# A two-block transformer kernel on one core: the gate and up products of both feed-forwards computed as 2x2 blocks with seven products in place of eight

## The chip, the cores and the metric

The kernel runs on 1 core of one Trainium2 chip. The time is that of one execution on the device, in microseconds (us); lower is better. Engines are named as in the profile: PE is TensorE (matmuls), PEld its weight loads, DVE is VectorE, ACT is ScalarE, POOL is GpSimd, SP issues most DMAs.

## The reference

Two transformer blocks follow each other on 512 tokens of width 1024. The change touches only the feed-forward of each block, and of it only the gate and the up product:

```python
# first block
hffn = modulate(rmsnorm(x, g_norm2[l]), shift2, scale2)
a, u = jnp.split(jnp.einsum('bsd,df->bsf', hffn, w_ffn_in[l]), 2, axis=-1)
x = x + gate2[:, None, :] * jnp.einsum('bsf,fd->bsd', jax.nn.silu(a) * u, w_ffn_out[l])
...
# second block
h = rmsnorm_2(x, norm_ffn[l])
x = x + (jax.nn.silu(h @ w_ffn_gate[l]) * (h @ w_ffn_up[l])) @ w_ffn_down[l]
```

The model width is 1024 (KT = 8 slices of 128), the feed-forward width 2816 (FT = 22 tiles of 128), in float32 throughout. All that stands ahead of the feed-forwards (adaptive modulation, stick-breaking attention, retention, sparse attention, gated linear attention, output projections) is computed as before.

## The kernel before

Activations lie transposed: a tile has 128 features on the partitions and the 512 tokens along the row. A float32 product is made of three passes in the type float32r: every operand is split into a high part (a float32r copy) and a low part (what the copy lost), and the product is high x high, low x high and high x low. So each 128x128 piece of a weight costs three matmuls of 512 columns, each with its own weight load:

```python
T.matmul(ps, wh, xh, start=j["first"] and k == 0, stop=False)   # L1438
pe.wait_ge("w_lo_" + j["lo"], j["low"])
T.matmul(ps, wl, xh, start=False, stop=False)                    # L1440
low_done(pe, j["x"], j["x0"] + k)
t = T.matmul(ps, wh, xl, start=False, stop=j["stop"] and last)  # L1443
```

**Jobs.** The work of TensorE is a list of jobs. A job multiplies one half of a weight block (1024 inputs x 128 outputs) with 512 tokens: 8 slices x 3 = 24 matmuls into one PSUM bank. SP loads a block (1 MB, 1024 x 256 weights) into one of three staging buffers `STG`; a buffer may be filled again when both halves of its block are split. ACT makes the high part `WH` (L2135), DVE or POOL the low part `WL` (L1721 on DVE, L2472 and L2473 on POOL, two halves), in a ring of three of 1024 columns. Job n+2's weights are prepared ahead of job n (`prepare(what + lead)`). In both feed-forwards the low parts are made on DVE.

**Feed-forward.** `ffn(tag, ...)` is run with tag "a" and "b" for the two blocks. The 22 tiles are done in two lots (FA = 12, then 10), each lot first its gate and up jobs, two gate and two up tiles in turn, and then its share of the down product. A gate product is read out of PSUM by ACT with Silu in block a (L2320); in block b, DVE multiplies it with the row `RT` of norm factors (L1882), ACT applies Silu (L2323) and POOL multiplies with `RT` (L2521). An up product is multiplied with the gate's tile by DVE (L1891); then ACT makes the high part (L2109) and DVE the low part (L1698) of the result, which the down product reads. The first three jobs of block a are interleaved (`trio`), since their input tiles come one by one from the norm.

**Order.** The program of all engines is planned in Python: `Plan.emit` writes each operation into one list, and every engine executes its own part of that list strictly in that order, waiting on semaphores. Background work (generators in `fore`) is slipped in at `slot()` after each slice of a job. PSUM has eight banks in four rings: G (0, 1, 2) for jobs, Z (3, 4), C (5, 6) and O (7) for everything else. During the gate and up jobs of block a, the setup of a bias table for the second block (`setup2`) runs in the background; its copies are DMAs that POOL issues (L2510, L2515).

Of the kernel before, what the change touches and what calls it, by code (L numbers as in the profile page):

```python
# [76 lines left out]

class Plan:
# [4 lines left out]
    RINGS = {"G": (0, 1, 2), "Z": (3, 4), "C": (5, 6), "O": (7,)}  # L83

    def __init__(self):
# [7 lines left out]
        self.rate, self.credit, self.ahead = 0.0, 0.0, 0  # L93

# [24 lines left out]
    def split(self, what, k, lo):  # L119

        self.hi[what, k] = len(self.hi) + 1
        self.n_lo[lo] += 1
        self.lo[what, k] = (lo, self.n_lo[lo])

# [68 lines left out]
    def prep(self, n):  # L193
# [4 lines left out]
        for b in range(j["b"], j["b"] + j.get("loads", 3)):  # L198
            self.load(b)
        if j["ada"] is not None:  # L200
            j["steps"] = self.ada(j["ada"], j["b"])
            self.side.append(j["steps"])
            return
        self.parts(n)

    def parts(self, n):

        j = self.jobs[n]
        j["no"] = self.counts.get("split", 0)
# [3 lines left out]
        if j["last"] and "row" not in j:  # L213
            self.blocks[j["b"]]["done"] = ("w_lo_" + j["lo"], j["low"])

    def ada(self, a, b):
# [4 lines left out]
        self.blocks[b]["done"] = ("ada", 2 * (a + 1))  # L221
# [14 lines left out]
    def run(self):  # L236
        for what, rate in self.entries:
            if rate is None:
                what()
                continue  # L240
# [9 lines left out]
def make_plan():  # L250
# [358 lines left out]
    def setup2():  # L609
        emit("bias_load")  # L610
        for _ in range(24):
# [7 lines left out]
        for hh in range(8):  # L619
            for _ in range(20):  # L620
                yield
            emit("bias_copy", hh)

    def norm2():
# [11 lines left out]
        p.fore.append(setup2())  # L636
    do(norm2)

    def ffn(tag, x, wa, wu, u0, wd, lo):
        held = []  # L640

        def au_job(which, t, key, trio):
            def fn(n):
# [3 lines left out]
                elif trio == 0:  # L647
                    for m in range(n, n + 3):
                        take("G", ("gemm", m, 0), 0)
                    for k in range(6):  # L650
                        for m in range(n, n + 3):
                            emit("k", m, 0, k)
                    for m in range(n, n + 3):
                        for k in range(6, KT):
                            emit("k", m, 0, k)
                        p.gemms += 1
# [16 lines left out]
        def down_job(lot, f, x0, first, stop):  # L673
            def fn(n):
                key = ("down", tag, lot, f)
                if first:
                    take("G", key, 0)
# [12 lines left out]

        for lot, (f0, nf) in enumerate(((0, FA), (FA, FT - FA))):
            do(lambda lot=lot: p.mark(("ffn", tag, lot)))
            for f2 in range(nf // 2):
                for which, w, c0 in (("a", wa, 0), ("u", wu, u0)):
                    b = p.block(w, c0 + (f0 + 2 * f2) * P)
                    for half in range(2):
# [3 lines left out]
                        p.job(b, half, au_job(which, f0 + t, (("f" + tag, lot), t), trio), x=x, lo=lo)  # L700
            stage(1.5)
            do(p.finish)
            for f2 in range(4):
                for x0 in (0, nf // 2):
                    b = p.block(wd, f2 * 256, k0=f0 + x0, kn=nf // 2)
                    for half in range(2):
                        p.job(b, half, down_job(lot, 2 * f2 + half, x0, x0 == 0, x0 > 0), x=("f" + tag, lot),
                              x0=x0, n=nf // 2, first=x0 == 0, stop=x0 > 0, lo=lo)
# [322 lines left out]
    def factors4():  # L1031
# [6 lines left out]
        p.known.add("r4")  # L1038

# [22 lines left out]
kv_even v_st a_gsq a_gate p_gate v_mn p_al v_ag a_ae v_as av a_silu p_silu a_y a_r5 v_y p_y  # L1062
# [15 lines left out]
def program(nc, a, out, scratch):  # L1078
    p = make_plan()
    nth, bank, jobs, of, marks = p.nth, p.bank, p.jobs, p.of, p.marks  # L1080
    by_no = {j["no"]: j for j in jobs if j["ada"] is None}
# [5 lines left out]
    with base:  # L1087
# [4 lines left out]
        WH = [sb(f"wh{i}", [P, 1024], F32R) for i in range(3)]  # L1092
        WL = [sb(f"wl{i}", [P, 1024], F32R) for i in range(3)]
# [24 lines left out]
        rt3 = cell(4)  # L1118
# [38 lines left out]
        with ExitStack() as ph:  # L1157
            fHa = sb("fHa", [P, FA, S], F32R, ctx=ph)
            fLa = sb("fLa", [P, FA, S], F32R, ctx=ph)
            one_hot, few = sb("one_hot", [P, 640], ctx=ph), sb("few", [P, 8], ctx=ph)  # L1160
            brow = sb("brow", [P, 640], ctx=ph)
        with ExitStack() as ph:
# [24 lines left out]
        with ExitStack() as ph:  # L1187
            h2H = sb("h2H", [P, KT, S], F32R, ctx=ph)
            h2L = sb("h2L", [P, KT, S], F32R, ctx=ph)
            fHb = sb("fHb", [P, FA - KT, S], F32R, ctx=ph)  # L1190
            fLb = sb("fLb", [P, FA - KT, S], F32R, ctx=ph)
# [29 lines left out]
        def weights(j):  # L1221

            i = j["no"] % 3
            if "row" in j:
                one = lambda x: x[:, 0:768].rearrange("p (k c) -> p k c", k=1)
                return one(ROW[j["row"] % 3]), one(WH[i]), one(WL[i])
# [9 lines left out]
            hi = WH[i][:, 0:kk * ww].rearrange("p (k c) -> p k c", k=kk)  # L1236
            return src, hi, WL[i][:, 0:kk * ww].rearrange("p (k c) -> p k c", k=kk)
# [1375 lines left out]
```

## Time and profile before

| what | value |
|---|---|
| median of 3 runs | 1879.16 us (1879.11 to 1880.97) |
| profiled execution, its own time | 1879.4 us |
| span in the profile (first to last instruction) | 1877.6 us |
| mean granted clock of TensorE | 0.995 of full speed |
| PE busy | 1840.6 us (98%) in 8444 matmuls |
| PEld, DVE, ACT, POOL busy | 1430.2, 833.7, 681.1, 570.3 us |
| gate and up of block a: lot 0, lot 1 | 843.1 to 981.1 us, 1048.3 to 1160.3 us |
| down of block a: lot 0, lot 1 | 981.1 to 1048.3 us, 1160.3 to 1216.3 us |
| gate and up, lot 1 of block b | 1697.5 to 1809.5 us |

The span lies 1.8 us below the execution's own time. The mean duration of a matmul in the views contains the latency through the array, and matmuls overlap; what one costs in a stream is the distance between two starts. A weight load overlaps the matmul before it. The stretches are read from where the operands of L1438 change their names (`hH` is the input of gate and up, `fHa` that of down).

### The profile page before, as it was taken

What the parts mean: (1) busy time and instruction counts of PE and PEld (TensorE: products, weight loads), DVE (VectorE), ACT (ScalarE), POOL (GpSimd) and SP (SyncE); (2) the same over time, 40 slices, a digit from 0 to 9 for tenths busy, and PEclk for the clock granted to TensorE, in tenths of its full rate; (3) what the DMA queues carried; (4) which work ended last, traced back from release to release, by engine and by line L of the source; (5) the groups of instructions that cost most, each with busy time, mean ns of one, the idle gap of its engine ahead of it and who ended that gap; (6) DMA issues with size and microseconds to landing.
All of it is one profiled execution on the core that took longest, in us unless ns stands there. A gap on an engine that the chain in (4) does not pass through costs nothing.

```text
span 1877.6 us, 20958 instructions
## 1 busy us (share of the span) xinstructions
PE 1840.6 (98%) x8444; PEld 1430.2 (76%) x8444; DVE 833.7 (44%) x1234; ACT 681.1 (36%) x1004; POOL 570.3 (30%) x437
## 2 busy tenths in 40 slices
PE   5999999999999999999999999999999999999997
PEld 3777778878777777877888888777776788888886
DVE  6676551434251303334333333548777644334433
ACT  4555552223232323333322222535455532222222
POOL 4633344646365534421000000144556211001100
PEclk9999999999999999999999999999999999999999
DMA  7422212535443223323423232423221222233221
GB/s 287 145 68 69 68 60 95 194 135 174 140 135 112 68 68 99 125 90 96 142 68 105 97 97 63 115 90 95 75 90 57 68 90 90 85 105 103 82 73 70
DMA packets 158850, 191.84 MB, mean 102 GB/s; under 512 B 10345, under 2 KB 141689, under 8 KB 158370
## 3 DMA queue, kind: packets, MB, share of 16 engines
q1 hardware_dynamic: 156898, 181.77, 29.6%
q0 software_dynamic: 1104, 5.24, 1.0%
q10 hardware_dynamic: 752, 3.49, 0.5%
q8 instruction: 67, 1.10, 0.3%
q14 instruction: 29, 0.24, 0.0%
HBM read 188.37 MB, written 4.72 MB: 103 GB/s over the span
## 4 chain that ended last, share of the span: by engine, by line
PE 93%; DVE 5%; ACT 2%; issue 1%; DMA 0%; DVEq 0%; SPq 0%; ACTq 0%
PE bank L1438 28%; PE bank L1443 27%; PE bank L1440 27%; PE bank L1518 2%; PE bank L1452 2%; DVE stg L1730 1%; PE bank L1468 1%; PE bank L1488 1%; PE bank L1504 1%; DVE left L1760 1%; PE bank L1667 1%; PE bank L1646 1%; PE bank L1654 0%; DVE small L1734 0%; DMA X<-in_x_t 0%
## 5 line engine op out<-in xcount | busy, mean ns | idle before, releaser
L1438 PE MATMUL bank<-hH,wh 128*128 128x512 f32 x1392 | 569.0, 409 | 3.3 <-ACT hH L2109 3.0
L1443 PE MATMUL bank<-hL,wh 128*128 128x512 f32 x1392 | 551.0, 396 | 0.0
L1440 PE MATMUL bank<-hH,wl 128*128 128x512 f32 x1392 | 550.9, 396 | 0.0
L2472 POOL TENSOR_TENSOR wl<-stg,wh 128x512 fp32r<-128x512 f32 x150 | 202.9, 1353 | 766.7 <-ACT wh L2135 766.5
L2135 ACT ACTIVATE wh<-stg 128x1024 fp32r<-128x1024 f32 (+2 forms) x302 | 300.3, 996 | 260.2 <-PE bank L1443 260.0
L1438 PEld LDWEIGHTS bank<-hH,wh 128*128 128x128 f32 x1392 | 262.1, 188 | 81.7 <-issue 23.3
L1443 PEld LDWEIGHTS bank<-hL,wh 128*128 128x128 f32 x1392 | 262.0, 188 | 63.7 <-DVE hL L1874 0.5
L1440 PEld LDWEIGHTS bank<-hH,wl 128*128 128x128 f32 x1392 | 262.3, 188 | 59.1 <-issue 2.6
L1721 DVE TENSOR_TENSOR wl<-stg,wh 128x1024 fp32r<-128x1024 f32 (+2 forms) x152 | 170.7, 1125 | 216.2 <-ACT wh L2135 215.7
L2473 POOL TENSOR_TENSOR wl<-stg,wh 128x512 fp32r<-128x512 f32 x150 | 204.3, 1362 | 0.0
L1438 PE MATMUL bank<-h2H,wh 128*128 128x512 f32 x352 | 139.6, 397 | 0.0
L1440 PE MATMUL bank<-h2H,wl 128*128 128x512 f32 x352 | 139.2, 395 | 0.0
L1443 PE MATMUL bank<-h2L,wh 128*128 128x512 f32 x352 | 139.2, 395 | 0.0
L1730 DVE CUSTOM_DVE_ANT_0 stg<-stg,cb,col 128x1024 f32<-128x1024 f32 x48 | 83.6, 1775 | 82.1 <-DMA stg<-in_w_ada_t 82.1
L2521 POOL TENSOR_TENSOR tmps<-tmps,SQ 128x512 f32<-128x512 f32 x22 | 28.5, 1297 | 291.2 <-ACT tmps L2323 291.2
L1440 PEld LDWEIGHTS bank<-h2H,wl 128*128 128x128 f32 x352 | 66.2, 188 | 16.2 <-issue 0.2
L1438 PEld LDWEIGHTS bank<-h2H,wh 128*128 128x128 f32 x352 | 66.2, 188 | 16.1 <-issue 0.2
L1443 PEld LDWEIGHTS bank<-h2L,wh 128*128 128x128 f32 x352 | 66.2, 188 | 15.9
L1891 DVE TENSOR_TENSOR tmps<-bank,tmps 128x512 f32<-128x512 f32 x44 | 30.4, 692 | 94.5 <-PE bank L1443 94.5
L1438 PE MATMUL bank<-fHa,wh 128*128 128x512 f32 x176 | 69.6, 396 | 0.0
L1440 PE MATMUL bank<-fHa,wl 128*128 128x512 f32 x176 | 69.6, 396 | 0.0
L1443 PE MATMUL bank<-fLa,wh 128*128 128x512 f32 x176 | 69.6, 396 | 0.0
(304 smaller groups left out, 2287.7 us busy)
## 6 DMA issues: line engine op xcount, KB each, us to landing
stg<-in_w_in SPq DMA_DIRECT2D x54, 1024.0 KB, 5.1
stg<-in_w_ada_t SPq DMA_DIRECT2D x48, 512.0 KB, 4.4
stg<-in_w_ffn_in SPq DMA_DIRECT2D x22, 1024.0 KB, 5.1
stg<-in_w_ffn_gate SPq DMA_DIRECT2D x11, 1024.0 KB, 5.3
stg<-in_w_ffn_up SPq DMA_DIRECT2D x11, 1024.0 KB, 5.2
stg<-in_w_proj_ret SPq DMA_DIRECT2D x8, 1024.0 KB, 5.1
stg<-in_w_out SPq DMA_DIRECT2D x8, 1024.0 KB, 5.1
stg<-in_w_ffn_out SPq DMA_DIRECT2D x8, 768.0 KB, 4.3
```

Source lines behind the costliest of these rows:

```text
L1438: T.matmul(ps, wh, xh, start=j["first"] and k == 0, stop=False)
L1440: T.matmul(ps, wl, xh, start=False, stop=False)
L1443: t = T.matmul(ps, wh, xl, start=False, stop=j["stop"] and last)
L1452: t = T.transpose(zb[:, i * P:(i + 1) * P], src[:, i * P:(i + 1) * P], ident[:, :])
L1518: t = T.matmul(cb[:, j * P:S], v[:, j, d * P:(d + 1) * P], TMP[4 + n][:, off:off + w], start=j == 0, stop=j == 3)
L1721: V.tensor_tensor(lo, src, hi, ALU.subtract).then_inc(s["w_lo_dve"], 1)
L1730: V.tensor_tensor_reduce(w, w, CB[:, :], 1.0, C("b_ada", tile), ALU.mult, ALU.add, mod[:, tile:tile + 1]).then_inc(s["ada"], 1)
L1891: V.tensor_tensor(tt[:, :], gb[:, :], tt[:, :], ALU.mult).then_inc(empty(("gemm", n, 0)), 1)
L2135: A_.activation(hi, src, ACTF.Copy).then_inc(s["w_hi"], 1)
L2472: G.tensor_tensor(lo[:, 0:h, :], src[:, 0:h, :], hi[:, 0:h, :], ALU.subtract)
L2473: G.tensor_tensor(lo[:, h:, :], src[:, h:, :], hi[:, h:, :], ALU.subtract).then_inc(s["w_lo_pool"], 1)
L2521: G.tensor_tensor(tt[:, :], tt[:, :], RT[:, :], ALU.mult).then_inc(s["p_silu"], 1)
```

## The change

**Groups of seven products.** Apart from the first two gate and the first two up tiles of each block, gate and up are no longer done as jobs but as groups. A group is one weight block: 1024 inputs x 256 outputs for 512 tokens, what were two jobs. Weights and inputs are cut into 2x2 blocks (even and odd slices k, first and second 128 outputs, first and second 256 tokens), and the Winograd form of Strassen's scheme takes seven products of such blocks in place of eight. There are 10 groups in each lot, 20 in each block, 40 in all. A product m is `mult(g, m, k)` for four slices k, three matmuls of 256 columns each, so 12 matmuls, and 84 for a group.

**Sums.** `combine(tag)` forms four combinations T1 to T4 of input blocks once per block (DVE `combo`, ACT `combo_high`, DVE `combo_low`, each 128x1024), from a plain float32 copy of the input that ACT makes slice by slice (`HF`). For each group DVE forms four combinations S1 to S4 of its weight blocks (`sum`, 128x512, into PSUM banks 3, 4 and 5). Each of the seven weight operands of a group (three blocks as they are, four sums) gets its high part on ACT (`quad_high`, 128x512) and its low part on DVE if it is a sum, on POOL otherwise (`quad_low`).

**Accumulations.** Three accumulations are in flight for a group: the own bank (ring G) takes products 1, 6, 7 and 4 one on top of the other, bank 6 takes product 2, and bank 7 takes product 5 and then product 3. Between the products they are read: ACT copies 2, 5 and 3 to SBUF, DVE adds the own bank after 1, 6 and 7 (`part`, 128x256 each). The next product on the same bank waits for that reading.

**Rows.** The two output rows of a group: gate rows are finished by ACT in block a, by DVE or POOL, ACT and POOL in block b (`row_mult`, `row_silu`, `row_scale`); both rows of an up group are formed on DVE, and so are their low parts (`row_mult`, `row_low`), with the high part on ACT (`row_high`).

**Order.** `fast()` writes the order of products of a lot by hand; in steady state product 1 of group g is followed by 4 of g-1, 5 of g+1, 6 of g, 2 and 3 of g+1, 7 of g. `before(i)` issues low parts, sums and high parts ahead of item i, up to three items ahead. The ring of weight operands becomes six halves of 512 columns. The jobs that stay (first four of each block, down) go through the same ring.

```diff
+QUADS = {1: "11", 2: "12", 3: "S4", 4: "22", 5: "S1", 6: "S2", 7: "S3"}
...
+                items.append((g, 1))
+                if e:
+                    items.append((groups[e - 1], 4))
+                items += [(nxt, 5)] if nxt is not None else tail[:1]
+                items.append((g, 6))
+                items += [(nxt, 2), (nxt, 3)] if nxt is not None else tail[1:2]
+                items.append((g, 7))
...
+            for g in groups:
+                for which, i in ((1, where[g, 5] - 4), (2, where[g, 5] - 1), (4, where[g, 3] - 3), (3, where[g, 7] - 3)):
...
+            def before(i):
+                while lows:
+                    low(*lows.pop(0))
+                due.extend(sums.get(i, ()))
+                while due and ready(*due[0]):
+                    add(*due.pop(0))
...
+                        if state["next"] > i + (3 if m in (1, 2, 4, 5) else 2) or not p.done(len(p.units) - 6):
+                            return
...
+                        emit("quad_high", g, m)
+                        lows.append((g, m))
...
-        WH = [sb(f"wh{i}", [P, 1024], F32R) for i in range(3)]
-        WL = [sb(f"wl{i}", [P, 1024], F32R) for i in range(3)]
+        WH = sb("wh", [P, 6, S], F32R)
+        WL = sb("wl", [P, 6, S], F32R)
...
+            def mult(g, m, k):
...
+                if k == 0:
+                    if m in (1, 2, 5):
+                        free(pe, ({1: "own", 2: "p2", 5: "p53"}[m], g))
+                    else:
+                        ticked(pe, "C", g, {6: 1, 7: 6, 4: 7, 3: 5}[m])
+                pe.wait_ge("w_hi", quads[g, m]["hi"])
+                high_done(pe, *of_x)
+                T.matmul(ps, wh[:, k, :], xh, start=k == 0 and m in (1, 2, 5), stop=False, skip_group_check=True)
+                pe.wait_ge(*quads[g, m]["lo"])
+                T.matmul(ps, wl[:, k, :], xh, start=False, stop=False, skip_group_check=True)
+                low_done(pe, *of_x)
+                t = T.matmul(ps, wh[:, k, :], xl, start=False, stop=k == KT // 2 - 1, skip_group_check=True)
...
+                V.tensor_tensor(sum_of(g, which), x, y, op).then_inc(s["v_s"], 1)
...
+                    V.tensor_tensor(lo, src, hi, ALU.subtract).then_inc(s["w_lo_dve"], 1)
...
+                    V.tensor_tensor(kept(g, other), half_of(g, m), kept(g, other), ALU.add).then_inc(s["v_c"], 1)
...
+                        V.tensor_tensor(dst[:, :], dst[:, :], TMP[4 + 2 * (g % 2)][:, :], ALU.mult).then_inc(s["v_f"], 1)
...
+                    V.tensor_tensor(dst[:, 0:256], half_of(g, 4), dst[:, 0:256], ALU.mult).then_inc(empty(("own", g)), 1)
+                    ticked(ve, "C", g, 7)
+                    V.tensor_tensor(dst[:, 256:512], dst[:, 256:512], kept(g, 5), ALU.mult).then_inc(s["v_f"], 1)
...
+                low(*fkey(x["tag"], x["t"] + row - 1), row_of(g, row)[:, :])
...
+                A_.activation(hi, src, ACTF.Copy).then_inc(s["w_hi"], 1)
...
+                    G.tensor_tensor(lo, src, hi, ALU.subtract).then_inc(s["w_lo_pool"], 1)
```

## Rows read from the trace of the kernel before

**Rows 1.** The page: engines over the whole span, and TensorE's granted clock in 40 slices.
```profile
PE 1840.6 (98%) x8444; PEld 1430.2 (76%) x8444; DVE 833.7 (44%) x1234; ACT 681.1 (36%) x1004; POOL 570.3 (30%) x437
...
PEclk9999999999999999999999999999999999999999
```

**Rows 2.** Busy time by stretch: lot 1 of gate and up in blocks a and b.
```profile
core 0: us, PE busy (x) PEld busy (x) DVE busy (x) ACT busy (x) POOL busy (x), PEclk, DMA share, GB/s
...
1048.30:1160.30 112.00, 112.00 (x482) 90.24 (x480) 36.84 (x39) 30.14 (x39) 0.00 (x0) 1.00 0.26 86
...
1697.50:1809.50 112.00, 112.00 (x482) 90.24 (x481) 46.53 (x49) 30.44 (x39) 12.97 (x10) 1.00 0.28 86
```

**Rows 3.** Waits of PE over the whole span: total us, times, longest.
```profile
PE bank L1438 <- ACT hH L2109: 3.0, 1, 3.0
```

**Rows 4.** Groups by shape, PE, 1048.3 to 1160.3 us: busy, mean ns.
```profile
L1438 PE MATMUL bank<-hH,wh 128*128 128x512 f32 x160 | 63.3, 396 | 0.0
```

**Rows 5.** Timeline of PE, float32r in steady state: start, duration in us.
```profile
1100.10 0.39 PE L1438 MATMUL bank<-hH,wh 128*128 128x512 f32 x1
...
1101.50 0.39 PE L1438 MATMUL bank<-hH,wh 128*128 128x512 f32 x1
```

**Rows 6.** Timeline of PE, float32 matmuls of 128 columns in a row.
```profile
1335.18 1.05 PE L1626 MATMUL bank<-tmps,GV 128*128 128x128 f32 x8
1336.07 1.06 PE L1626 MATMUL bank<-tmp,GV 128*128 128x128 f32 x8
```

**Rows 7.** Groups by shape, PE, whole span: float32 matmuls of 512 columns.
```profile
L1518 PE MATMUL bank<-tmps,rv 128*128 128x512 f32 x32 | 16.5, 596 | 0.0
```

**Rows 8.** Weight loads, timeline and groups by shape.
```profile
511.07 0.19 PEld L1438 LDWEIGHTS bank<-hH,wh 128*128 128x128 f32 x1
511.18 0.19 PEld L1440 LDWEIGHTS bank<-hH,wl 128*128 128x128 f32 x1
...
L1626 PEld LDWEIGHTS bank<-tmps,GV 128*128 128x128 f32 x16 | 2.0, 191 | 0.4 <-issue 0.4
```

**Rows 9.** Timeline of PE at half clock: float32r at 844 us, float32 at 15 us.
```profile
844.41 0.63 PE L1438 MATMUL bank<-hH,wh 128*128 128x512 f32 x1
844.84 0.63 PE L1440 MATMUL bank<-hH,wl 128*128 128x512 f32 x1
...
15.14 1.06 PE L1400 MATMUL bank<-tmps,matf 128*128 128x512 f32 x1
15.99 1.06 PE L1401 MATMUL bank<-tmps,matf 128*128 128x512 f32 x1
```

**Rows 10.** Groups by shape of DVE and ACT, 850 to 1220 us.
```profile
L1721 DVE TENSOR_TENSOR wl<-stg,wh 128x1024 fp32r<-128x1024 f32 x41 | 50.3, 1226 | 90.0 <-ACT wh L2135 90.0
L1721 DVE TENSOR_TENSOR wl<-stg,wh 128x640 fp32r<-128x640 f32 x16 | 12.9, 821 | 13.4 <-ACT wh L2135 13.4
L1891 DVE TENSOR_TENSOR tmps<-bank,tmps 128x512 f32<-128x512 f32 x22 | 15.2, 691 | 50.6 <-PE bank L1443 50.6
...
L2135 ACT ACTIVATE wh<-stg 128x640 fp32r<-128x640 f32 x16 | 11.4, 728 | 9.4 <-PE bank L1443 9.4
L2320 ACT ACTIVATE tmps<-bank 128x512 f32<-128x512 f32 x22 | 13.0, 597 | 75.9 <-PE bank L1443 75.9
...
L2109 ACT ACTIVATE fHa<-tmps 128x512 fp32r<-128x512 f32 x22 | 13.9, 632 | 92.8 <-DVE tmps L1891 92.8
```

**Rows 11.** Timeline of DVE, ACT and POOL in block b.
```profile
1563.26 0.69 DVE L1891 TENSOR_TENSOR tmps<-bank,tmps 128x512 f32<-128x512 f32 x1 [2.03 <-PE bank L1443]
1563.98 0.63 ACT L2109 ACTIVATE hH<-tmps 128x512 fp32r<-128x512 f32 x1 [4.02 <-DVE tmps L1891]
1564.72 0.69 DVE L1698 TENSOR_TENSOR hL<-tmps,hH 128x512 fp32r<-128x512 f32 x1 [0.77 <-ACT hH L2109]
...
1570.29 1.30 POOL L2521 TENSOR_TENSOR tmps<-tmps,SQ 128x512 f32<-128x512 f32 x1 [15.50 <-ACT tmps L2323]
...
1571.19 1.48 DVE L1721 TENSOR_TENSOR wl<-stg,wh 128x1024 fp32r<-128x1024 f32 x1 [1.65 <-ACT wh L2135]
```

**Rows 12.** Groups of POOL: weights' low halves, whole span; bias copies, 850 to 1220 us.
```profile
L2472 POOL TENSOR_TENSOR wl<-stg,wh 128x512 fp32r<-128x512 f32 x150 | 202.9, 1353 | 766.7 <-ACT wh L2135 766.5
...
L2515 POOL DMA_DIRECT2D scratch_bias<-scratch_bias x8 | 4.2, 536 | 5.1 <-DMA scratch_bias<-brow 5.1
```

**Rows 13.** DMA issues: KB each, median us to landing.
```profile
stg<-in_w_ffn_in SPq DMA_DIRECT2D x22, 1024.0 KB, 5.1
```

More of the change, by code:

```diff
@@ L610, in setup2 @@
         emit("bias_load")
-        for _ in range(24):
+        for _ in range(16):
             yield
@@ L691, in ffn @@
+        starts, plain = {}, {}
         for lot, (f0, nf) in enumerate(((0, FA), (FA, FT - FA))):
-            do(lambda lot=lot: p.mark(("ffn", tag, lot)))
+            if not lot or tag not in FAST:
+                do(lambda lot=lot: p.mark(("ffn", tag, lot)))
+            groups = []
             for f2 in range(nf // 2):
@@ L700, in ffn, with first @@
                         p.job(b, half, au_job(which, f0 + t, (("f" + tag, lot), t), trio), x=x, lo=lo)
+                if tag in FAST and lot == 0 and f2 == 0:
+                    stage(3)
             stage(1.5)
[L702 to L708, printed above, removed]
+            last = len(p.jobs)
+            halves = [(f2, x0) for f2 in range(4) for x0 in (0, nf // 2)]
+            if groups:
+                start = last - len(groups) - 2
+                lead = [start, start + 1]
+                plain[start] = p.jobs[start]["fn"]
+                run = fast(lot, groups, lead, [last + e for e in range(5)])
+                def first(n, run=run, fn=plain[start]):
+                    p.jobs[n]["fn"] = fn
+                    run(n)
+                p.jobs[start]["fn"] = first
+                halves[1], halves[2] = halves[2], halves[1]
+            else:
+                do(p.finish)
+            for f2, x0 in halves:
+                b = p.block(wd, f2 * 256, k0=f0 + x0, kn=nf // 2)
+                for half in range(2):
+                    p.job(b, half, down_job(lot, 2 * f2 + half, x0, x0 == 0, x0 > 0), x=("f" + tag, lot),
+                          x0=x0, n=nf // 2, first=x0 == 0, stop=x0 > 0, lo=lo)
             stage(0)
@@ L2314, in ffn_a, with row_high @@
+            def row_high(g, row):
+                x, dst = groups[g], row_of(g, row)
+                if row == 2:
+                    emptied(ac, ("own", g))
+                ticked(ac, "out", g, row)
+                ac.wait_ge("gemm", marks["ffn", x["tag"], x["lot"]])
+                high(*fkey(x["tag"], x["t"] + row - 1), dst[:, :])
             def ffn_a(tag, t, n):
```

442 lines of the change are left out of this document (413 added, 29 removed).

## The prediction, written before the changed kernel had run

> **What bounds the kernel now.** I read the page first. TensorE is busy 98% of the span at full clock in all 40 slices but for rounding; every other engine is under 45% [rows 1]. Then the busy time by stretch: in lot 1 of both blocks TensorE is busy 112.00 of 112.00 us, with DVE at 33% and 42%, ACT at 27%, POOL at 0 and 12% [rows 2]. The waits of PE show one wait of 3.0 us at the start of block a's feed-forward and none inside gate and up [rows 3]. So gate and up last as long as their matmuls: 20 tiles x 24 matmuls in 112.0 us are 233.3 ns each, and the timeline says the same, six starts in 1.40 us [rows 2, 5]. The recorded 396 ns is longer, since the array's latency is in it [rows 4]. Nothing but fewer or cheaper matmuls can shorten these stretches, and anything that makes TensorE wait lengthens them.
>
> **What is removed.** 40 groups take the place of 80 jobs: 1920 matmuls of 512 columns, 40 x 48 x 0.2333 = 448.0 us.
>
> **What is added on TensorE.** 40 x 84 = 3360 matmuls of 256 columns. In columns this is 7/8 of before, so all hangs on what 256 columns of float32r cost; the trace has no such matmul. The bounds:
> - Half of 233.3 is 116.7 ns, if the whole cost grows with the columns.
> - 512 columns at 2.4 GHz are 213.3 ns, so 20 ns are over. If these are paid per matmul, 256 columns cost 106.7 + 20 = 127 ns.
> - Below: float32 matmuls of 128 columns start every (1336.07 - 1335.18) / 8 = 111 ns [rows 6]. They take two cycles a column, as 512 of them last 596 ns and the latency left over, 596 - 427 = 169 ns, is that of a float32r matmul to within 14 ns (396 - 213 = 183) [rows 4, 7]. So 256 cycles with a new weight in each can go at 111 ns.
>
> Which? At half clock (the 1.2 GHz level) starts are 844.84 - 844.41 = 0.43 us apart, 512 cycles and nothing over, and the latency is 0.63 - 0.43 = 0.20 us against 1.06 - 0.85 = 0.21 us for float32 [rows 9]. A fixed 20 ns per float32r matmul should show in that latency and doesn't; a limit on how fast its columns come in would vanish at half clock, as it does. So I take the proportional case, with 1 ns on top for what float32 shows over its 107: 118 ns. The sum is 3360 x 0.118 = 396.5 us, a gain of 51.5 us. A group costs 9.91 us in place of 11.20, a product 1.42 us. At 127 ns the gain is 21 us, at 111 ns 75 us, and at 133.3 ns it is nil.
>
> The Trainium skill (TensorE: Matmul & The Clock Gate, section Back-to-back issue gap) gives columns / 2.4 plus 2.5 ns: 109 ns for 256 columns, which would make the matmuls' gain 82 us. It gives 216 ns for 512, where this trace shows 233, so here it is too low for float32r.
>
> **The weight loads** double in share: 84 for 9.91 us. A load is recorded at 188 to 191 ns, which would be 15.8 us. But loads with 191 ns each follow at 111 ns [rows 6, 8], and two loads of the very kind used here start 0.11 us apart [rows 8]. So they overlap each other, and I cost them at nothing beside a 118 ns matmul.
>
> **What is added on the other engines,** per group. A DVE operation on 512 elements takes 0.69 us, on 256 elements 0.69 - 256 x (1226 - 821) / 384 ns = 0.42 us [rows 10]. ACT takes 0.60 to 0.63 us for 512, about 0.43 for 256 [rows 10]; POOL 1.35 us for a low part, 1.30 for a product [rows 11, 12].
> - DVE, gate: four sums, four low parts, three parts: 8 x 0.69 + 3 x 0.42 = 6.8 us (7.6 in block b, with two halves of a row). Up: the same and 0.69 + 2 x 0.42 + 2 x 0.69 for both rows and their low parts = 9.7 us. Mean 8.3 to 8.7 of 9.9 us, up to 88%, from under half before [rows 2].
> - ACT: 7 x 0.63 + 3 x 0.43 + 1.3 to 1.5 = 7.0 to 7.2 us, 72%.
> - POOL: 3 x 1.35 = 4.1 us; in block b a gate group has three more products, 8.0 us.
> - DMA: the same bytes; a 1 MB block lands in 5.1 us [rows 13] and is wanted every 9.9. A buffer is held for some 14 of a group's 7-item steps, two groups, and three exist: a load has some 10 us. SP's loads now wait for two events, both early enough. Nothing.
>
> All of this lies beside TensorE as long as it is in time. Where it isn't: the chain to a sum's weight is DVE sum, ACT high, DVE low: 0.69 + 0.63 + 0.69 plus two handovers (1563.95 to 1563.98, 1564.61 to 1564.72 [rows 11]), 2.15 us, started two or three products (2.8 to 4.2 us) ahead. It would fit alone. But DVE is strictly in order, and what stands before the low part in its queue waits for TensorE: after product 6 the order is the part (0.42), in the group after an up group also a row's low part (0.69), then the low part for product 3 (0.69). That is 1.8 us after the end of product 6, and the second matmul of product 3 wants it after one product and 0.12 us, 1.54 us. So TensorE comes some 0.25 us late there; likewise after product 4, two half rows and a low part are 1.53 us against 1.54. Behind a late low part, the next product's part is late as well.
>
> To this comes the port. A DVE operation with two SBUF inputs that met a POOL operation (1570.29 to 1571.59) took 1.48 us in place of 1.23: it stood for part of the overlap [rows 10, 11]. An up group has four to five such DVE operations (S1, row products, row low parts) of 0.4 to 0.7 us, and POOL is at work 41% of the time: some 0.3 us each, 1.2 to 1.5 us, where DVE has 0.2 us to spare; a gate group has one. The Trainium skill (SBUF — State Buffer, section Who interferes with whom) has the same as an exclusive lock between GpSimd and a DVE operation with two SBUF inputs; the trace agrees, 0.25 us in that row.
>
> I take a mean wait of TensorE of 0.4 us a group, between 0 (all hidden) and 1.3 (all gain gone): 40 x 0.4 = 16 us. Each is under 1 us, so I expect the clock to stay full, as it does through the waits inside the attention.
>
> **Edges.** Copies for `HF` on ACT (0.7 us a slice) lie under 9 matmuls (2.1 us) a slice. The combinations (8 DVE operations of 1.23 us, 9.8 us) lie under the four plain jobs of 22.4 us, which keep DVE busy for another 8. POOL's bias copies stood 5.1 us for a DMA [rows 12]; before nothing was queued behind them, now low parts of weights are, worth 0 to 5 us once. Starts and ends of four lots, 0 to 1 us each. I take 4 us together.
>
> **Sum.** -448.0 + 396.5 + 16 + 4 = -31.5 us against 1879.4 us of the profiled execution (span 1877.6): 1847.9. The median of the runs is 0.2 us lower, 1879.2: **1848 us**.
>
> **The rivals.**
> - **The 20 ns are per matmul** (127 ns). For: the rows at full clock leave it open. Against: half clock. Products get longer (1.52 us), so waits shrink to some 0.2 us a group: -448 + 426.7 + 8 + 4 = -9 us, **1870 us**.
> - **VectorE sets the pace.** With the port, an up group's 9.7 becomes 11 us and a pair of groups 18.5 to 19, less some overlap of neighbours, but its chain through ACT and its waits for products leave holes. At 10.9 us a group 40 x (11.2 - 10.9) - 4 = 8 us are gained: **1871 us**. Past 11.1 us a group it is slower. For: 88% and strict order. Against: half of the operations take a PSUM input and are free of the port, and neighbours on DVE overlap a little.
> - **Short matmuls run at the 111 ns of float32.** Then the product is 1.33 us and waits are longer (0.6 us): -448 + 373 + 24 + 4 = -47, **1832 us**. Against: 233 for 512.
> - **Slower: weight loads bound the stream.** If a float32r matmul must find its load complete, a pair costs 188 ns: 3360 x 0.188 = 631.7, +184 us, **2063 us**. It decides from 133 ns on. For: TensorE never showed float32r below 512 columns. Against: [rows 6, 8], 111 ns.
>
> The Trainium skill (Perfetto Trace Analysis, section Identifying the Most-Contended Engine) judges TensorE by the busy share of its weight loads, not by its matmuls. By that rule this change goes from 81% in these stretches to over 100%, and speaks against it: this is the last rival.
>
> **How the numbers follow.** Forecast (1836 to 1862) 0.46; 20 ns per matmul 0.16; VectorE's pace 0.16, of it 0.09 faster, 0.03 same, 0.04 slower; 111 ns 0.09; weight loads 0.13. Faster by over 0.2% (3.8 us; about what a measurement can tell here): 0.46 + 0.15 + 0.09 + 0.09 = 0.79. Same 0.01 + 0.03 = 0.04. Slower 0.04 + 0.13 = 0.17. The range leaves out the weight loads (0.13), the slow tail of VectorE's pace and the lowest tail: 1822 to 1874.
>
> **What would show it.** Starts of the new matmuls 117 to 119 ns apart in the timeline (127: first rival; 188: last). Lot 1 of block a 103 us long in place of 112, with PE's idle time some 4 us in it, released by DVE (low parts of sums, parts), most in or behind up groups. DVE over 80% busy there, its operations with two SBUF inputs longer than 0.69 us where POOL works. Weight loads recorded at 188 ns that overlap. The down stretches unchanged at 67.2 and 56.0 us. The prediction is wrong if short float32r matmuls cost over 127 ns, or if waits pass 1 us a group.

## The result, and the profile after

The changed kernel takes 1869.54 us (median of 5 runs, 1869.32 to 1871.87) against 1879.36 us before (5 runs, 1879.11 to 1880.97): ratio 0.995, 95% interval 0.9935 to 0.9964. It is 9.8 us faster where 31.5 were forecast. The profiled execution took 1869.38 us, its span is 1867.6 us against 1877.6, so the spans differ by 10.0 us; the account below is made for these.

The page of the changed kernel (engines, TensorE's busy share and its granted clock in 40 slices) answers to [rows 1]:

```profile
PE 1806.1 (97%) x9884; PEld 1466.8 (79%) x9884; DVE 1013.5 (54%) x1642; ACT 806.2 (43%) x1358; POOL 744.9 (40%) x567
...
PE   6999999999999999998999999999999899999997
...
PEclk9999999999999999998999999999999999999999
```

TensorE is busy 34 us less, but the span is only 10 us shorter: the rest has become idle time. Busy time by stretch, inside lots of gate and up (block a lot 1, block b lot 1 and lot 0), answers to [rows 2]:

```profile
core 0: us, PE busy (x) PEld busy (x) DVE busy (x) ACT busy (x) POOL busy (x), PEclk, DMA share, GB/s
1050.00:1150.00 100.00, 98.58 (x804) 95.61 (x802) 74.67 (x126) 55.15 (x118) 35.30 (x27) 1.00 0.27 88
1700.00:1800.00 100.00, 96.17 (x785) 92.12 (x784) 79.78 (x132) 53.61 (x110) 57.25 (x42) 1.00 0.28 88
1518.00:1638.00 120.00, 114.42 (x894) 107.95 (x894) 90.23 (x151) 60.36 (x122) 60.02 (x45) 1.00 0.28 89
```

No engine is full: DVE went from 33 to 75% in block a and from 42 to 80% in block b, and still TensorE has holes, more of them in b, where POOL works 57% of the time. The waits of PE (total us, times, longest) answer to [rows 3], whose 3.0 us (L1438 there) is still there at L1756; shown are those that lie in the two feed-forwards or at their edges and are new:

```profile
PE bank L1788 <- DVE wl L2270: 9.7, 27, 1.3
...
PE bank L1756 <- ACT tmps L2817: 4.7, 1, 4.7
...
PE bank L1894 <- DVE tmps L2366: 4.3, 1, 4.3
...
PE bank L1786 <- DVE tmps L2286: 2.1, 2, 1.2
```

L1788 is the second matmul of a product, the one that reads the weight's low part; L2270 forms that low part. A wait that is no longer than what is still in the array doesn't show as idle, so this view misses part of it. The steady step is in the timeline, which answers to [rows 5]:

```profile
905.71 0.28 PE L1786 MATMUL bank<-hH,wh 128*128 128x256 f32 x1
...
907.12 0.28 PE L1786 MATMUL bank<-hH,wh 128*128 128x256 f32 x1
907.59 0.39 PE L1788 MATMUL bank<-hH,wl 128*128 128x256 f32 x1 [0.19 <-DVE wl L2270]
```

Twelve starts in 1.41 us are 117.5 ns each; then one matmul comes 0.47 us behind its predecessor, 0.35 us more than it should (0.46 by the ends of the two), and 0.19 of that shows as idle. So I took the end of each matmul against the end of the one before: over all 3342 such pairs in the four lots the undisturbed ones (3271, all under 135 ns) are 116.1 ns apart, and what goes beyond the step sums to 5.0 and 6.4 us in block a's two lots and 11.0 and 10.1 us in block b's, **32.6 us**. By these the account is: -448.0 + 3360 x 0.1161 (390.1) + 32.6 + edges = -10.0, which leaves **15.3 us for the edges**, the waits where a lot begins or ends. The forecast had 396.5, 16 and 4.

### The profile page after: what moved, and what is told of

Read it like the earlier page. It is cut to its first block, busy times and chain, and to the rows that moved or that the text cites. A ratio compares the mean times of both kernels' runs of the same rounds, so it can differ in the third digit from the quotient of the medians.

```text
span 1867.6 us, 25246 instructions
## 1 busy us (share of the span) xinstructions
PE 1806.1 (97%) x9884; PEld 1466.8 (79%) x9884; DVE 1013.5 (54%) x1642; ACT 806.2 (43%) x1358; POOL 744.9 (40%) x567
## 4 chain that ended last, share of the span: by engine, by line
PE 84%; DVE 9%; ACT 3%; issue 3%; DMA 0%; DVEq 0%; POOL 0%; SPq 0%; ACTq 0%
PE bank L1756 19%; PE bank L1761 19%; PE bank L1758 19%; PE bank L1788 6%; PE bank L1790 5%; PE bank L1786 5%; DVE wl L2270 2%; PE bank L1865 2%; PE bank L1799 2%; DVE stg L2077 1%; PE bank L1815 1%; PE bank L1835 1%; PE bank L1851 1%; DVE left L2107 1%; PE bank L2014 1%
## 5 line engine op out<-in xcount | busy, mean ns | idle before, releaser
L1756 PE MATMUL bank<-hH,wh 128*128 128x512 f32 x1072 | 443.6, 414 | 7.7 <-ACT tmps L2817 4.7
L1758 PE MATMUL bank<-hH,wl 128*128 128x512 f32 x1072 | 425.3, 397 | 0.0
L1761 PE MATMUL bank<-hL,wh 128*128 128x512 f32 x1072 | 424.9, 396 | 0.0
L2972 POOL TENSOR_TENSOR wl<-stg,wh 128x512 fp32r<-128x512 f32 x150 | 202.5, 1350 | 488.5 <-ACT wh L2577 488.3
L2577 ACT ACTIVATE wh<-stg 128x1024 fp32r<-128x1024 f32 (+2 forms) x222 | 216.5, 978 | 222.4 <-PE bank L1761 194.0
L3027 POOL TENSOR_TENSOR wl<-stg,wh 128x512 fp32r<-128x512 f32 x120 | 160.1, 1338 | 313.4 <-ACT wh L2770 313.3
L1756 PEld LDWEIGHTS bank<-hH,wh 128*128 128x128 f32 x1072 | 202.4, 189 | 71.4 <-issue 23.3
L2973 POOL TENSOR_TENSOR wl<-stg,wh 128x512 fp32r<-128x512 f32 x150 | 204.7, 1365 | 0.0
L2270 DVE TENSOR_TENSOR wl<-bank,wh 128x512 fp32r<-128x512 f32 x160 | 107.3, 681 | 2.7 <-ACT wh L2770 2.7
L1788 PE MATMUL bank<-tHb,wl 128*128 128x256 f32 x320 | 91.7, 286 | 5.8 <-DVE wl L2270 4.9
L1788 PE MATMUL bank<-tHa,wl 128*128 128x256 f32 x320 | 91.8, 287 | 2.4 <-DVE wl L2270 1.3
L1786 PE MATMUL bank<-tHb,wh 128*128 128x256 f32 x320 | 89.0, 278 | 2.1 <-DVE tmps L2286 2.1
L1786 PE MATMUL bank<-tHa,wh 128*128 128x256 f32 x320 | 89.9, 281 | 0.0
L1790 PE MATMUL bank<-tLa,wh 128*128 128x256 f32 x320 | 89.8, 281 | 0.0
```

Source lines behind the costliest of these rows:

```text
L1786: T.matmul(ps, wh[:, k, :], xh, start=k == 0 and m in (1, 2, 5), stop=False, skip_group_check=True)
L1788: T.matmul(ps, wl[:, k, :], xh, start=False, stop=False, skip_group_check=True)
L1790: t = T.matmul(ps, wh[:, k, :], xl, start=False, stop=k == KT // 2 - 1, skip_group_check=True)
L2270: V.tensor_tensor(lo, src, hi, ALU.subtract).then_inc(s["w_lo_dve"], 1)
L2577: A_.activation(hi, src, ACTF.Copy).then_inc(s["w_hi"], 1)
L2972: G.tensor_tensor(lo[:, 0:h, :], src[:, 0:h, :], hi[:, 0:h, :], ALU.subtract)
```

## The experiments

Medians are device time; where a ratio stands, it is to the kernel before on the same chip (medians of 1880.5 to 1881.4 us there).

**The price of 256 columns by itself.** The kernel before, with each 512-column matmul of gate and up issued as two of 256 columns on the same weights (each brings its own weight load), no other change:

```diff
-T.matmul(ps, wh, xh, start=j["first"] and k == 0, stop=False)
+for c in (slice(0, 256), slice(256, 512)):   # for the jobs of hn2 and h5
+    T.matmul(ps[:, c], wh, xh[:, c], start=first and c.start == 0, stop=False)
```

> The kernel before, in which each of the 2112 matmuls of 512 columns of the gate and up jobs is issued as two of 256 columns with the same weights, each with its own weight load; nothing else changes, and the result is the same sum. If a float32r matmul costs in proportion to its columns (116 to 117 ns for 256), the time stays: 1879 us within 2. If some 20 ns are paid per matmul (127 ns), 2112 x 20 ns = 42 us more, 1921 us. If a pair must wait for its whole recorded weight load (188 ns), 2112 x 143 ns = 302 us more, 2181 us.

Measured: 1871.31 us (4 runs), ratio 0.9941 (0.9924 to 0.9958). The timeline (two matmuls a row):

```profile
1100.05 0.39 PE L1448 MATMUL bank<-hL,wh 128*128 128x256 f32 x2
...
1101.19 0.39 PE L1445 MATMUL bank<-hH,wl 128*128 128x256 f32 x2
```

Five pairs in 1.14 us: 227 ns for two, 113.3 ns each over some 4200 of them, where one of 512 takes 233.3. So the 20 ns over 213.3 are not a price for each matmul, the first rival falls, and two short matmuls are even cheaper than one long one, 8 us under the expected time: 2112 x 6.6 = 13.9 us came out as 9 in the medians and 14.6 in the profiled spans (1863.0); the four executions took 1864.8 to 1871.9 us, and why they differ is open. The same with four of 128:

> As the run before it, with four matmuls of 128 columns in place of one of 512, 8448 in all. If the columns alone count (58 ns each), the time stays at 1879 us. If loading the next weights bounds the stream at the 109 to 111 ns that float32 matmuls of 128 columns show, 2112 x (4 x 0.110 - 0.233) us = 437 us more, 2316 us. With 188 ns a load it would be 1096 us more. This tells how far 256 columns are from that bound.

Measured: 2560.74 us (one run). At full clock 110 to 114 ns for each 128 columns (mean 111.7), nearly what 256 take: float32r matmuls of 128 columns that each bring a load came no faster than that, just under a product's step. The last rival ("must find its load complete", 188 ns) falls. The page's granted clock, a stretch inside block a's lot 0, and the end of that lot in the timeline show more:

```profile
PEclk9999999999999555555559999999999999999999
...
1000.00:1100.00 100.00, 100.00 (x470) 100.00 (x471) 10.28 (x11) 7.82 (x10) 0.00 (x0) 0.50 0.07 22
...
1334.51 1.05 PE L1448 MATMUL bank<-hL,wh 128*128 128x128 f32 x4
1335.36 0.73 PE L1450 MATMUL bank<-fHa,wh 128*128 128x512 f32 x1
...
1337.17 0.56 PE L1452 MATMUL bank<-fHa,wl 128*128 128x512 f32 x1
1337.57 0.39 PE L1454 MATMUL bank<-fLa,wh 128*128 128x512 f32 x1
```

The granted clock fell to 0.50, the 1.2 GHz level, at the norm's waits (a wait of 3.0 us ends at 842 us), as in every kernel here. In the others it is back within 7 us; here it stayed at 0.50 through the whole stream of 128-column matmuls, 213 ns each and PE busy 100 of 100 us, to 1337 us, and rose 2 us after the first 512-column ones. Lot 1 of the same block, which began at full clock, ran at full clock. So the expectation's 110 ns stood at full clock; of the 680 us that the run takes more than the kernel before, some 235 (about 2300 matmuls at 213 in place of 112 ns) are the clock's, a third.

**The order on VectorE.** In the changed kernel a part of a product stands ahead of the next low part. Here the low parts that are due go first:

```diff
+                while lows:
+                    low(*lows.pop(0))
                 p.gemms += 1
                 p.mults[g, m] = p.gemms
```

> The changed kernel; the low parts of the weight operands are emitted before the reading of the product that is running (part and row steps) and no longer behind it, on VectorE and on GpSimd. Nothing is added or left out. Theory, the queue: TensorE waits inside the groups (0.58 us a group in block a, 0.9 in block b) since a low part stands behind operations that wait for a product; with it ahead, 20 to 30 us of waits go: 1840 to 1850 us. Rival, the pace: VectorE with 8.3 to 8.7 us of work a group plus what the shared port costs sets the pace, and the waits only move to the readings of the banks: 1863 to 1870 us.

Measured: 1870.78 us, ratio 0.9943 (0.9927 to 0.996), the same total. But the blocks moved apart: excess (what goes beyond the step, as above) 0.6 and 1.8 us in block a (from 5.0 and 6.4), 14.9 and 15.0 in block b (from 11.0 and 10.1; the next expectation has 15.9 for the 14.9). In block a the prediction's cause is thereby shown: those waits come from the order on VectorE. In block b a new chain formed, one wait of 1.65 us and one of 1.3 a pair. Timelines of ACT, POOL, DVE and PE there:

```profile
1546.88 0.63 ACT L2793 ACTIVATE tmps<-tmps 128x512 f32<-128x512 f32 x1 [1.46 <-POOL tmps L3038]
1547.42 1.06 ACT L2772 ACTIVATE wh<-bank 128x512 fp32r<-128x512 f32 x2
...
1543.43 1.72 POOL L3029 TENSOR_TENSOR wl<-stg,wh 128x512 fp32r<-128x512 f32 x1 [3.83 <-ACT wh L2772]
1545.12 1.73 POOL L3038 TENSOR_TENSOR tmps<-tmps,SQ 128x512 f32<-128x512 f32 x1
...
1548.03 0.69 DVE L2272 TENSOR_TENSOR wl<-bank,wh 128x512 fp32r<-128x512 f32 x1 [2.32 <-ACT wh L2772]
1548.64 0.75 DVE L2288 TENSOR_TENSOR tmps<-bank,tmps 128x256 f32<-128x256 f32 x2
...
1549.11 0.38 PE L1788 MATMUL bank<-tHb,wh 128*128 128x256 f32 x1 [1.39 <-DVE tmps L2288]
```

Read backwards: PE waits for a part on DVE (L2288), which now stands behind the low part (L2272), which waits 2.32 us for ACT's high part, which stands behind the gate row's Silu (L2793), which waits for POOL's product (L3038), which stood behind POOL's low part (L3029). The low part is ahead of the part now, so the late high part reaches the bank. The next edit therefore takes the Silu out of the way:

```diff
-                        at(i + e + (row == 1), what)
+                        at(i + e + (row == 1) + (not u and tag == "b" and e > 0), what)
```

> The changed kernel with the low parts of a block emitted ahead of the next part on VectorE (as in lows_ahead), and in addition, in block b, the gate row's Silu and scale steps one item later. In lows_ahead block b's groups lost 15.9 and 15.0 us to waits, two a pair, because ScalarE's Silu of the gate row waited 1.46 us for GpSimd's low part. Theory: with the Silu one item later those two waits go, and block b's excess falls from 31 us to about 5 to 8, giving 1845 to 1853 us. Rival: the row's later result makes the up row of the same pair late instead, the excess stays near 30 us and the time near 1870.

Measured: **1859.26 us**, ratio 0.9884 (0.987 to 0.9899). Excess 0.6, 1.8, 10.6 and 8.9, together 21.8 us, 10.8 less than in the changed kernel; the span is 9.8 us shorter. The theory had the right cause and too large a size: of 29.9 us in block b 19.5 stayed. What keeps them (DVE, POOL, PE in block b):

```profile
1553.23 1.80 DVE L2296 TENSOR_TENSOR tmps<-tmps 128x512 f32<-128x512 f32 x1
1554.95 1.78 DVE L2266 TENSOR_TENSOR bank<-stg 128x512 f32<-128x512 f32 x1
1557.40 0.69 DVE L2272 TENSOR_TENSOR wl<-bank,wh 128x512 fp32r<-128x512 f32 x1 [0.67 <-ACT wh L2772]
...
1553.18 1.30 POOL L3029 TENSOR_TENSOR wl<-stg,wh 128x512 fp32r<-128x512 f32 x1 [3.12 <-ACT wh L2772]
1554.44 1.74 POOL L3043 TENSOR_TENSOR tmps<-tmps,SQ 128x512 f32<-128x512 f32 x1
1556.14 1.72 POOL L3029 TENSOR_TENSOR wl<-stg,wh 128x512 fp32r<-128x512 f32 x1
...
1558.47 0.38 PE L1788 MATMUL bank<-tHb,wh 128*128 128x256 f32 x1 [1.17 <-DVE tmps L2288]
```

The row product (L2296) and the sum of the first weights (L2266, `bank<-stg`), both with two SBUF inputs, take 1.80 and 1.78 us beside POOL's operations, and POOL's 1.74 instead of 1.30.

**The port.** The changed kernel, with GpSimd forming one of the four column slices of the low part of each of its blocks, three left out of the computation:

```diff
-G.tensor_tensor(lo, src, hi, ALU.subtract)
+G.tensor_tensor(lo[:, 0:1, :], src[:, 0:1, :], hi[:, 0:1, :], ALU.subtract)
```

> The changed kernel with GpSimd forming only one of the four column slices of the low part of each of its weight blocks (the other three are left out of the computation: their low parts keep what stood there). GpSimd's low part is then some 0.4 us in place of 1.3 to 1.8. Theory: the waits before product 7 (0.39 us a pair in block a, 0.7 in block b) come from VectorE's row product, which takes 1.43 and 1.70 us beside GpSimd's low part against 0.7 alone; they vanish, and the other waits of a pair (parts and row lows on VectorE alone) stay: excess inside groups from 32.6 to about 20 us, time near 1858 us. Rival: the waits come from the length of VectorE's own chain alone: excess stays above 28 us.

Measured: 1858.94 us, ratio 0.9881 (0.9867 to 0.9896). Excess 3.2, 4.8, 6.7 and 7.2, together 21.9 us, 10.7 less. The order on VectorE is as in the changed kernel, so the two can be laid side by side. VectorE in a pair of block a, the changed kernel first:

```profile
895.70 0.68 DVE L2270 TENSOR_TENSOR wl<-bank,wh 128x512 fp32r<-128x512 f32 x1
896.30 1.43 DVE L2294 TENSOR_TENSOR tmps<-tmps 128x512 f32<-128x512 f32 x1
897.65 0.68 DVE L2270 TENSOR_TENSOR wl<-bank,wh 128x512 fp32r<-128x512 f32 x1
898.25 1.34 DVE L2264 TENSOR_TENSOR bank<-stg 128x512 f32<-128x512 f32 x1
```

and with GpSimd's short low parts:

```profile
894.97 0.68 DVE L2270 TENSOR_TENSOR wl<-bank,wh 128x512 fp32r<-128x512 f32 x1
895.57 0.68 DVE L2294 TENSOR_TENSOR tmps<-tmps 128x512 f32<-128x512 f32 x1
896.17 0.69 DVE L2270 TENSOR_TENSOR wl<-bank,wh 128x512 fp32r<-128x512 f32 x1
896.77 0.69 DVE L2264 TENSOR_TENSOR bank<-stg 128x512 f32<-128x512 f32 x1
```

The same row product takes 1.43 and 0.68 us, the same sum 1.34 and 0.69; the operations with a PSUM input (L2270) take 0.68 in both. The low part behind the row product, the one that product 7 waits for, comes 0.75 us sooner. Order and port together, lows_silu with the short low parts (the same slices left out):

> lows_silu and pool_quarter together: low parts ahead of parts on VectorE, block b's Silu one item later, and GpSimd forming only one of the four column slices of the low part of each of its weight blocks (three slices left out of the computation). lows_silu keeps 21.8 us of waits inside the groups, of which 19.4 in block b, where VectorE's row product and sum took 1.80 and 1.78 us beside GpSimd's work. Theory: these are contention between VectorE and GpSimd, so with GpSimd nearly idle the waits in block b fall to a few us and the time to 1843 to 1848 us. Rival: they are the length of the chain high part, low part, part: 1855 us or more.

Measured: 1847.87 us, ratio 0.9824 (0.9811 to 0.9838), excess 0.2, 1.8, 3.2 and 4.4, together 9.5 us. So of the 32.6 us of waits inside the groups 23.1 go with these two causes, each worth 10.7 to 12.4, and the span goes down by 21.7. It is also, to the microsecond, the time that was predicted, reached only with the waits taken down to 9.5 us, the edges as large as they were and three slices left out.

**The edges.** At 1491 us in the changed kernel TensorE waits 4.35 us for the last square of a norm (L2366), where [rows 3] list no such wait and the trace of before has one of 0.40 us. ACT and PE there:

```profile
1488.52 0.72 ACT L2551 ACTIVATE h2H<-XR,col 128x512 fp32r<-128x512 f32 x1 [1.89 <-DVE XR L2520]
1489.15 0.70 ACT L2943 ACTIVATE hb<-XR,col 128x512 f32<-128x512 f32 x1
1489.76 0.61 ACT L2744 ACTIVATE tmps<-XR 128x512 f32<-128x512 f32 x1
...
1491.24 2.04 PE L1894 MATMUL bank<-tmps,matf 128*128 128x512 f32 x2 [4.35 <-DVE tmps L2366]
```

The copy for `HF` (L2943) stands ahead of the square (L2744). Moved behind it:

```diff
                     high("h5", f, XR[:, f, :], scale=C("norm_ffn_2", f))
-                    if "b" in FAST:
-                        A_.activation(HF["b"][:, f, :], XR[:, f, :], ACTF.Copy, ...)
                 # square
+                if which == "n4" and "b" in FAST:
+                    A_.activation(HF["b"][:, f, :], XR[:, f, :], ACTF.Copy, ...)
```

> The changed kernel; in the second block's output projection ScalarE makes the plain copy for the combinations behind the square of the same tile, no longer ahead of it. Theory: the copy (0.7 us) lies in the chain VectorE add, ScalarE high part, copy, square, VectorE add of squares, which is longer than TensorE's 2.8 us a tile, so that TensorE waits 4.3 us for the last sum of squares where it waited 0.4 before, and then runs at half clock: 4 to 6 us come back, 1864 to 1866 us. Rival: VectorE's queue is late there for its other work: 1869 to 1870 us.

Measured: 1870.59 us, ratio 0.9945 (0.993 to 0.9959). The wait became 3.5 us. ACT and DVE, where the copy is now L2746:

```profile
1484.39 0.71 ACT L2746 ACTIVATE hb<-XR,col 128x512 f32<-128x512 f32 x1
1485.01 1.04 ACT L2577 ACTIVATE wh<-stg 128x1024 fp32r<-128x1024 f32 x1
1486.09 1.22 DVE L2068 TENSOR_TENSOR wl<-stg,wh 128x1024 fp32r<-128x1024 f32 x1 [0.66 <-ACT wh L2577]
1487.23 0.68 DVE L2520 TENSOR_TENSOR XR<-bank,XR 128x512 f32<-128x512 f32 x1
```

The copy now delays a weight's high part on ACT, whose low part stands ahead of the next tile's addition on DVE (L2520): two tiles take 7.9 us from addition to addition in the changed kernel, 7.5 here and 6.9 before. And what was won at 1491 us was lost again at 1511: TensorE got there sooner, but the high part that it needs there (L2577, behind the combinations and a Silu on ACT) came only 0.65 us sooner, so that TensorE came 3.7 us late in place of 1.9 and then ran at the lower clock. The total stayed the same.

At 869 us TensorE waits 4.67 us for a Silu (L2817) that releases its bank. ACT there, in the changed kernel:

```profile
865.21 1.06 ACT L2760 ACTIVATE tHa<-ta 128x1024 fp32r<-128x1024 f32 x1 [2.55 <-DVE ta L2237]
866.17 1.04 ACT L2577 ACTIVATE wh<-stg 128x1024 fp32r<-128x1024 f32 x1
867.23 1.28 ACT L2817 ACT_TABLE_LOAD   x1
868.52 1.08 ACT L2817 ACTIVATE tmps<-bank 128x512 f32<-128x512 f32 x2
...
869.17 0.71 PE L1756 MATMUL bank<-hH,wh 128*128 128x512 f32 x1 [4.67 <-ACT tmps L2817]
```

ACT stood 2.55 us for VectorE's combination (L2237), with the weight's high part and the Silu queued behind. Started later:

```diff
-            p.fore.append(turns(setup2(), combine("a")))
+            p.fore.append(turns(setup2(), rested()))   # 24 idle turns, then combine("a")
```

> The changed kernel with the combinations of block a's residual started 24 idle turns later, so that the last of them comes behind the trio's Silu in ScalarE's queue. Theory: the 4.67 us wait of TensorE at 869 us and the half clock after it (together some 6 us) come from ScalarE's queue standing in the chain of combinations; with the chain behind it they go, about 1864 us. Rival: the chain of combinations (14.4 us) is needed by the first products themselves, so that the same wait moves to the first product or its first part, and the time stays within 1 us of 1869.5.

Measured: 1869.53 us, ratio 0.9935 (0.9918 to 0.9952), the rival's number. Its reason holds in part: the wait at 869 us shrank to 3.5 us, since only the last of the combinations came behind the Silu, and a matmul of the first product then came 0.4 us later than in the changed kernel. The rest went to the clock, which was lower for longer behind the shorter wait (mean granted clock from 865 to 885 us 0.83, against 0.91 in the changed kernel), and the profiled span was no shorter (1869.9 against 1867.6). Whether all of the edge can be hidden by an earlier start of the chain wasn't tried.

**One block alone.** `FAST = "a"` with the low parts ahead:

```diff
-FAST = "ab"
+FAST = "a"
```

> Seven products in block a alone, with the low parts ahead (lows_ahead); block b's groups as in the kernel before. By the sum: 960 matmuls of 0.2333 us gone, 1680 of 0.1161 in their place, minus 29.0 us; waits inside the groups 2.3 us; the edge at 869 us some 5 us: 1860 us. Block b would then be worth next to nothing in lows_silu (1859.3), whose 19.4 us of waits and 6 us of edges take 25 of its 29 us back. Rival: what is lost lies between the blocks or in the clock and not in block b's waits: only_a then stands clearly off, under 1855 or over 1866.

Measured: 1863.27 us, ratio 0.9908 (0.9894 to 0.9921), 3 us off the sum's 1860: the step of block a's groups is 118.0 ns here, and the sum took 116.1, which makes 3.2 us. Block b's edge is gone with it (L1896 waits 0.4 us). Against 1859.26 with both blocks, block b's seven products return 4 of the 29 us that the sum gives their matmuls.

**Versions that beat both kernels.** What split256 showed can be had wherever 512 columns go through TensorE. First in the kernel before, for every float32r matmul of a job:

```diff
+cut = [slice(0, 256), slice(256, 512)]
-T.matmul(ps, wh, xh, ...)
+for c in cut: T.matmul(ps[:, c], wh, xh[:, c], ...)   # likewise wl, xh and wh, xl
```

> The kernel before with every float32r matmul of 512 columns issued as two of 256 with the same weights (in split256 only those of gate and up). Theory: two of 256 take 226.7 ns where one of 512 takes 233.3, so about 6700 such matmuls give 44 us back, less what waits take up: 1836 to 1845 us. Rival: the short form pays only where the operands are ready well ahead, so the other stages, where weights' low parts come just in time, give nothing more than split256 did: near 1868 us.

Measured: 1850.68 us (4 runs, 1844.96 to 1862.01, wider than any other kernel here), ratio 0.9845 (0.9809 to 0.9881). Over all of them the short matmuls are 114.4 ns apart: 113 to 114 for three quarters of them, 117 to 119 for most of the others. So 4.6 ns come back for each long one, and 31 us of the 44 that were forecast. The same on top of lows_silu and of only_a:

> lows_silu with every float32r matmul of 512 columns outside the groups (4752) issued as two of 256. In split_all this was worth 4.6 ns for each matmul of 512 (2 x 114.4 ns against 233.4). Sum: 1859.3 less 22 us, 1837 us; rival: the stages beside the groups wait for weights, and only half of it comes, 1848 us.

> only_a with every float32r matmul of 512 columns (5712) issued as two of 256: 1860 less 5712 x 4.6 ns, 1834 us. Rival: as in best, half of it, 1847 us. If it stands level with best, block b's seven products are worth nothing beside the plain groups with short matmuls.

Measured: best 1845.67 us (5 runs), ratio 0.9818 (0.9804 to 0.9831); best_a **1842.89 us** (4 runs), ratio **0.9796** (0.9783 to 0.981), 38 us under the kernel before and 27 under the changed one. Its page:

```profile
PE 1796.3 (98%) x14972; PEld 1708.5 (93%) x14972; DVE 928.6 (50%) x1438; ACT 744.0 (40%) x1186; POOL 660.2 (36%) x497
```

TensorE is 98% busy again. best gave back 14 of the 22 us forecast, best_a 20 of 26; the undisturbed step outside the groups is 114.9 ns in best instead of split_all's 114.4; the rest of what is missing wasn't followed up. Block b with seven products is 3 us slower than block b as plain jobs with short matmuls.

## Why the prediction was off

Point by point, by its steps.

- **What is removed, and the price of 256 columns.** Right. 116.1 ns against the 118 taken: the matmuls gained 57.9 us against 51.5. The argument from half clock (no fixed price for each matmul) held; split256 shows it without the rest of the change. The rivals of 127, 111 and 188 ns fall.
- **"I take a mean wait of TensorE of 0.4 us a group."** This failed, by size: 0.81 us, 0.57 in block a and 1.05 in b, 32.6 us against 16. The mechanism named was right, and its own sign of being wrong ("if waits pass 1 us a group") came true in block b. The chain after product 6 ran as written: part at 905.91, row's low part 906.25, low part 906.85, TensorE at 907.59, which made it 0.46 us late where 0.25 was worked out; the two half rows and the low part also ran as written, 0.28 us late where nothing was. Three things were missing. The row product, ahead of the low part for product 7, was not among the chains looked at; it costs 0.4 us a pair of groups in a, 0.6 to 0.7 in b. The port was priced at 0.3 us an operation, from one row in which it took 0.25 us; it took 0.65 to 1.1 us in the rows above (against [rows 10, 11]), since a 0.69 us operation can lie wholly under one of POOL. And block b was given the same wait as a, though POOL's work there (8.0 against 4.1 us a gate group) stood in the same paragraph.
- **"Starts and ends of four lots, 0 to 1 us each. I take 4 us together."** This failed too: 15.3 us. Some 6.4 us lie at 869 us, some 6.3 at 1491 us, 1.9 at 1511; 0.8 us is there already when block a's feed-forward begins (843.87 against 843.05 us) and has nothing to do with an edge. The copies for `HF` were costed beside TensorE's nine matmuls a slice, but at the last slice there is no matmul left, and ACT's queue is in the norm's own chain. That this edge comes from block b's seven products is shown (it is gone in only_a); that the copies make it is read from the timelines, and copy_late, which only moved them, doesn't prove it. The combinations were costed by VectorE's busy time (9.8 us under 22.4), but each passes DVE, ACT and DVE in turn, and while ACT waits for them a weight's high part and a Silu stand behind it; combos_late took 1.2 us from that wait, so this cause too is shown only in part. On top of each long wait the clock fell to the 1.2 GHz level for some microseconds, which "each is under 1 us" had ruled out only for the groups.
- **DVE's load.** 75 and 80% against "over 80%" and "up to 88%": neighbours on DVE start 0.60 us apart and not 0.69.
- **The rival "VectorE sets the pace" gave 1871 us,** close to the time. Its reasons only half hold: the port and the strict order it named are shown, but VectorE never filled up, a pair of groups takes 20.9 us in a with 19.7 of matmuls, and 15 us of the time lost are not in the groups at all. That it came near is largely luck, as it is that the first rival, whose 127 ns falls, gave 1870 us.
- **Weight loads.** 84 loads for each group, 90 to 96% busy by the records, and no wait that they ended. The Trainium skill (Perfetto Trace Analysis, section Identifying the Most-Contended Engine) would have us judge by that share, beside the share of peak FLOPs; here it says nothing, since loads recorded at 188 ns overlap and follow at 113.

What stays open: why the step is 118 ns in block a's groups and 113.7 in block b's, with the same shapes (lows_ahead), when split256 has 113.3 in both; 1680 x 4.3 ns are 7 us. It isn't the groups as such: a fifth of split_all's matmuls, all in plain jobs, are 117 to 119 ns apart too.

## What to carry to other kernels

When fewer or cheaper matmuls are paid for with work on other engines, don't judge that work by busy shares: write down for each operand what stands ahead of it in each strict queue, in every variant of the loop (here gate and up, a and b), with the lengths that operations have beside the neighbour that shares their port. Long single waits at the seams, where there is no matmul left to hide behind, weigh as much as many small ones: here 14.6 us were lost at three seams, the lower clock behind the two longest waits included, and 32.6 in 71 small waits. And measure the price of a shape by itself: the cheapest edit of all, splitting 512 float32r columns in two, was worth three times the change.

## What the runs showed of the hardware

- Two float32r matmuls of 256 columns take 227 to 229 ns, one of 512 takes 233.3. The Trainium skill (TensorE: Matmul & The Clock Gate, section Back-to-back issue gap) gives 109 and 216 ns for these sizes by its formula, which it calls the isolated gap, and for streams of matmuls with their loads 81 ns (128 columns) and 131 ns (512); the float32r streams measured here took 111.7 ns for 128, 113 to 118 for 256 and 233 for 512.
- 128 float32r columns, each matmul with its load, take 110 to 114 ns at full clock (split128): from 256 columns down to 128 next to nothing is gained.
- A VectorE operation with two SBUF inputs of 512 elements takes 0.68 us alone, 1.2 to 1.8 beside GpSimd's, and GpSimd's goes from 1.30 to 1.73 (lows_silu, pool_quarter). One with a PSUM input stays at 0.68. The Trainium skill (SBUF — State Buffer, section Who interferes with whom) names a cause, a lock that only one of the two can hold; these runs agree with it and give its price.
- After a wait of 3.0 us, at which the granted clock fell to its lower level, a gapless stream of 128-column matmuls stayed there for 490 us (split128), while streams of 256 and 512 columns were back at the upper level within 7 (split256, the kernel before). The edges at 869 and 1491 us of the changed kernel show the short form of it: clock 0.91 and 0.77 in these two stretches.

```profile
865.00:885.00 20.00, 15.83 (x94) 14.14 (x95) 14.91 (x21) 11.03 (x19) 7.50 (x11) 0.91 0.54 133
1485.00:1500.00 15.00, 10.30 (x29) 6.13 (x28) 9.99 (x12) 9.82 (x14) 0.00 (x0) 0.77 0.22 70
```
